# Two-layer encoder trunk on 8 cores: convolution's first block inside the third input tile, and the second feed-forward's activations split in parts

## The diff under test

The projection of block 2 is cut in its two halves: TensorE takes the first, then the convolution of block 0, then the second half, then the convolution of block 1. In the second feed-forward ScalarE writes the high part of the normed activations straight from the norm, in 8 pieces; VectorE writes the low part in 8 pieces; GpSimd writes the full value (`act_f`), which only the residual needs. The first split group (`up_first`) takes all its products with the high part ahead of those with the low part. Chunks 4 to 7 of the feed-forward are split ahead of the norm, where 4 and 5 were; chunks 8 and later are split in another order against the first groups' gates, with a lead that starts at 8 chunks and grows by one a group to 12.

```diff
@@ -382,6 +382,9 @@
         IN_WIDE = NF
         PRE_DVE = 4
         PRE_RANK = [0, 1, None, 2]
+
+        def lead(g):
+            return min(HIGHS, 7 + g)
 
         def pre_of(n):
             return pre_own if n == 3 else pre_wide
@@ -861,14 +864,14 @@
                             ins.then_inc(y_ps, 1)
                     ins.then_inc(used, 1)
 
-            def wide_tiles(n, base, g, first):
+            def wide_tiles(n, base, g, first, parts=(0, 1)):
 
                 if g not in (0, 1, IN_WIDE, IN_WIDE + 1):
                     if g < IN_WIDE:
                         pe.wait_ge(wide_hid, g - 1)
                     else:
                         pe.wait_ge(glu_done, g - IN_WIDE - 1)
-                for part in range(2):
+                for part in parts:
                     weights = raw_chunk(base + part)
                     for k in range(NK):
                         if first and part == 0:
@@ -905,8 +908,14 @@
                 pe.wait_ge(block_out, b + 1)
                 return mm(MEAN[:, 0:OWN], ones[:], conv[:, b, :], start=b == 0, stop=b == NK - 1)
 
-            for b in range(1, NK):
-                wide_tiles(1, IN_CHUNK + 2 * b, IN_WIDE + b, b == 1)
+            wide_tiles(1, IN_CHUNK + 2, IN_WIDE + 1, True)
+            wide_tiles(1, IN_CHUNK + 4, IN_WIDE + 2, False, (0,))
+            convolve(0)
+            wide_tiles(1, IN_CHUNK + 4, IN_WIDE + 2, False, (1,))
+            convolve(1)
+            block_mean(0)
+            for b in range(3, NK):
+                wide_tiles(1, IN_CHUNK + 2 * b, IN_WIDE + b, False)
                 convolve(b - 1)
                 if b >= 2:
                     block_mean(b - 2)
@@ -921,6 +930,7 @@
             def turn_residual():
 
                 pe.wait_ge(hid_done, 1)
+                pe.wait_ge(act_f_done, NK)
                 for h in range(2):
                     for k in range(4):
                         ins = nc.tensor.transpose(bank[6 + h][:, tok[k]], act_f[:, 4 * h + k, :], ident[:])
@@ -928,8 +938,6 @@
 
             def up(g):
 
-                if g == 1:
-                    pe.wait_ge(act_lo_done, 1)
                 if g >= 3:
                     pe.wait_ge(hid_done, g - 1)
                 for kk in range(NK // 2):
@@ -939,6 +947,21 @@
                                        w_hi[:, halves[k % 2]], w_lo[:, halves[k % 2]], k == 0, k == NK - 1)
                     ins.then_inc(used, 1)
 
+            def up_first():
+
+                for k in range(NK):
+                    pe.wait_ge(act_hi_done, k + 1)
+                    w_hi, w_lo = chunk(FFN1_CHUNK + FIRST_RAW + k // 2)
+                    mm(bank[1][:], act_hi[:, k, :], w_hi[:, halves[k % 2]], start=k == 0, stop=False)
+                    mm(bank[1][:], act_hi[:, k, :], w_lo[:, halves[k % 2]], start=False, stop=False)
+                for k in range(NK):
+                    pe.wait_ge(act_lo_done, k + 1)
+                    c = FFN1_CHUNK + FIRST_RAW + k // 2
+                    ins = mm(bank[1][:], act_lo[:, k, :], high_ring[:, high_slot(c), halves[k % 2]],
+                             start=False, stop=k == NK - 1)
+                    if k % 2:
+                        ins.then_inc(used, 1)
+
             def turn_group(g):
 
                 pe.wait_ge(hid_done, g + 1)
@@ -948,10 +971,10 @@
                     ins = nc.tensor.transpose(bank[4 + g % 2][:, tok[b]], gate[:, g % 2, tok[b]], ident[:])
                 ins.then_inc(turn_ps, 1)
 
-            for g in range(1, GROUPS):
+            up_first()
+            for g in range(2, GROUPS):
                 up(g)
-                if g >= 2:
-                    turn_group(g - 1)
+                turn_group(g - 1)
                 if g == 2:
                     turn_residual()
 
@@ -1211,15 +1234,13 @@
             for m in range(NK):
                 act.wait_ge(gained, gained_before(2) + m + 1)
                 activate(act_3[:, m, :], conv[:, m, :], ACT.Silu, bias=cols[:, C_CB + m:C_CB + m + 1]).then_inc(act_done, 1)
-            high(chunk_item(FFN1_CHUNK + FIRST_RAW + 2))
+            high(chunk_item(FFN1_CHUNK + 2 * FIRST_RAW))
             squared(3, z)
             strip_rows(3)
             for k in range(NK):
                 act.wait_ge(gained, gained_before(3) + k // 4 + 1)
                 b = C_LB + 2 * NK + k
-                activate(act_f[:, k, :], z[:, k, 0:OWN], ACT.Identity, bias=cols[:, b:b + 1]).then_inc(act_f_done, 1)
-            act.wait_ge(act_f_done, NK)
-            copy(act_hi[:], act_f[:]).then_inc(act_hi_done, 1)
+                activate(act_hi[:, k, :], z[:, k, 0:OWN], ACT.Identity, bias=cols[:, b:b + 1]).then_inc(act_hi_done, 1)
 
             def residual_rows():
                 act.wait_ge(turned_ps, 1)
@@ -1232,16 +1253,17 @@
                 copy(hid_hi[:, 2 * g:2 * g + 2, :], bank[4 + g % 2][:, 0:WIDE].rearrange("p (k n) -> p k n", k=2)
                      ).then_inc(hid_hi_done, 1)
 
-            high(chunk_item(FFN1_CHUNK + 2 * FIRST_RAW))
+            high(chunk_item(FFN1_CHUNK + 2 * FIRST_RAW + 2))
             act.wait_ge(early_scaled, 3)
             for m in range(2):
                 ins = activate(early[:, 0, m, :], early[:, 0, m, :], ACT.Silu, bias=early_bias[:, m:m + 1])
             ins.then_inc(early_gate, 1)
-            high(chunk_item(FFN1_CHUNK + HIGHS))
+            high(chunk_item(FFN1_CHUNK + 12))
             act.wait_ge(hid_done, 1)
+            act.wait_ge(act_f_done, NK)
             copy(hid_hi[:, 0:2, :], early[:, 1]).then_inc(hid_hi_done, 1)
             for g in range(1, GROUPS):
-                high(chunk_item(FFN1_CHUNK + 4 * g + HIGHS))
+                high(chunk_item(FFN1_CHUNK + 4 * g + lead(g)))
                 wait_used(act, FFN1_CHUNK + 4 * g + 3)
                 if g >= 3:
                     act.wait_ge(turn_ps, g - 2)
@@ -1563,15 +1585,18 @@
             v.wait_ge(block_out, NK)
             centre(2, conv)
             gain_conv()
-            low(chunk_item(FFN1_CHUNK + FIRST_RAW + 2))
+            low(chunk_item(FFN1_CHUNK + 2 * FIRST_RAW))
             v.wait_ge(resid_done, NK)
             added(3, resid, 1.0)
             centre(3, z)
             gain_first(3, C_LG + 2 * NK)
             gain(3, z)
-            v.wait_ge(act_hi_done, 1)
-            tt(act_lo[:], act_f[:], act_hi[:], sub).then_inc(act_lo_done, 1)
-            low(chunk_item(FFN1_CHUNK + 2 * FIRST_RAW))
+            for k in range(NK):
+                v.wait_ge(act_hi_done, k + 1)
+                b = C_LB + 2 * NK + k
+                stt(out=act_lo[:, k, :], in0=z[:, k, 0:OWN], scalar=cols[:, b:b + 1], in1=act_hi[:, k, :],
+                    op0=ALU.add, op1=sub).then_inc(act_lo_done, 1)
+            low(chunk_item(FFN1_CHUNK + 2 * FIRST_RAW + 1))
             wait_used(v, FFN1_CHUNK + FIRST_RAW - 1)
             for m in range(4):
                 ps = bank[6 + m // 2][:, WIDE * (m % 2):WIDE * (m % 2) + OWN + 1]
@@ -1595,11 +1620,11 @@
                 tt(hid_lo[:, 2 * g:2 * g + 2, :], bank[4 + g % 2][:, 0:WIDE].rearrange("p (k n) -> p k n", k=2),
                    hid_hi[:, 2 * g:2 * g + 2, :], sub).then_inc(hid_lo_done, 1)
 
-            low(chunk_item(FFN1_CHUNK + 11))
+            low(chunk_item(FFN1_CHUNK + 12))
             v.wait_ge(hid_hi_done, 1)
             tt(hid_lo[:, 0:2, :], early[:, 1], hid_hi[:, 0:2, :], sub).then_inc(hid_lo_done, 1)
             for g in range(1, GROUPS):
-                low(chunk_item(FFN1_CHUNK + 4 * g + 11))
+                low(chunk_item(FFN1_CHUNK + 4 * g + min(lead(g), HIGHS - 1)))
                 v.wait_ge(gate_done, g)
                 tt(gate[:, g % 2, :], bank[g % 2][:, WIDE:2 * WIDE], gate[:, g % 2, :], ALU.mult
                    ).then_inc(hid_done, 1)
@@ -1759,6 +1784,10 @@
             lay_bias(3)
             gain_last(3)
             roots(R_NORM + 3, OWN)
+            for k in range(NK):
+                pool.wait_ge(gained, gained_before(3) + k // 4 + 1)
+                b = C_LB + 2 * NK + k
+                G.tensor_scalar(act_f[:, k, :], z[:, k, 0:OWN], cols[:, b:b + 1], None, ALU.add).then_inc(act_f_done, 1)
             pool.wait_ge(ln_var, 1)
             G.tensor_tensor(ln_root[:, 0:1], mean_var[:, 0, 1:2], minus_half[:, 0:1], ALU.pow).then_inc(ln_rooted, 1)
```

## What the kernel has to compute

```python
# layer 0: attention, then feed-forward; layer 1: convolution module, then feed-forward
def conformer_conv_mixer(x, w_in, b_in, dw, dw_b, ln_g, ln_b, w_out, b_out):
    h = x @ w_in + b_in
    h = h[..., :D] * jax.nn.sigmoid(h[..., D:])
    h = lax.conv_general_dilated(h, dw[:, None, :], (1,), [(15, 15)], ..., feature_group_count=D) + dw_b
    h = layer_norm(h, ln_g, ln_b)
    h = jax.nn.silu(h)
    return h @ w_out + b_out

def swiglu_ffn(x, w1, w3, w2):                  # D = 1024, D_FF = 2816
    return (jax.nn.silu(x @ w1) * (x @ w3)) @ w2

for i in range(2):
    h = mixer(x)                                # attention or convolution
    x = layer_norm(ALPHA * x + h, ln_g[i, 0], ln_b[i, 0])
    f = swiglu_ffn(x, ffn_w1[i], ffn_w3[i], ffn_w2[i])
    x = layer_norm(ALPHA * x + f, ln_g[i, 1], ln_b[i, 1])
```

## The kernel as it stood

| what | value |
|---|---|
| time, three runs | 562.52, 565.45, 647.67 us, median 565.45 |
| the profiled execution's own time | 562.95 us |
| its span, slowest core (core 3) | 561.1 us (558.4 to 561.1 over the cores) |
| TensorE matmuls busy | 535.4 us, 95% |
| VectorE busy | 258.3 us, 46% |
| ScalarE busy | 196.6 us, 35% |
| GpSimd busy | 102.2 us, 18% |
| chain that ended last | TensorE 82%, VectorE 9%, ScalarE 3%, DMA 3%, issue 2% |

### One profiled run, no edit

The page is one execution under the profiler, slowest core; times in us unless marked ns, Lnnn a source line. Parts: engine busy times, 40 slices in busy tenths (PEclk is TensorE's granted clock), DMA queues, the critical chain, the costliest instruction groups (busy, mean ns, idle before and its releaser), DMA issues.

```text
span 561.1 us, 9895 instructions; the slowest of 8 cores (558.4 to 561.1 us)
## 1 busy us (share of the span) xinstructions
PE 535.4 (95%) x4070; PEld 485.2 (86%) x4070; DVE 258.3 (46%) x554; ACT 196.6 (35%) x394; POOL 102.2 (18%) x133
## 2 busy tenths in 40 slices
PE   7899998999999999999999999998999989999995
PEld 6778886888888798999999999988997977888894
DVE  3324976766666423200000000046444249999774
ACT  3223574443433211200000100035435148987740
POOL 1122321709333422221220000031001020000000
PEclk8999999999999999999999999999999998999999
DMA  7894121103000089997877777744443867999601
GB/s 227 289 282 152 55 72 41 38 3 112 1 1 2 1 282 300 336 351 257 239 245 243 246 244 252 236 141 155 153 151 114 270 203 220 312 326 350 233 0 37
DMA packets 28267, 100.65 MB, mean 179 GB/s; under 512 B 3392, under 2 KB 3648, under 8 KB 28224
## 3 DMA queue, kind: packets, MB, share of 16 engines
q1 hardware_dynamic: 27360, 98.71, 54.2%
q0 software_dynamic: 288, 1.05, 0.5%
q10 hardware_dynamic: 576, 0.28, 0.2%
HBM read 99.50 MB, written 0.52 MB: 178 GB/s over the span
## 4 chain that ended last, share of the span: by engine, by line
PE 82%; DVE 9%; ACT 3%; DMA 3%; issue 2%; SPq 1%; DVEq 0%
PE bank L876 21%; PE st_ps L858 11%; PE st_ps L642 6%; PE bank L465 4%; PE bank L749 4%; PE bank L747 4%; PE bank L748 4%; PE bank L680 3%; DMA wq_f<-wq 3%; PE bank L451 3%; PE st_ps L900 2%; PE bank L616 2%; PE bank L453 2%; PE bank L452 2%; PE bank L659 2%; DVE low L1278 2%
## 5 line engine op out<-in xcount | busy, mean ns | idle before, releaser
L876 PE MATMUL bank<-act,raw 128*128 128x158 f32 x896 | 122.7, 298 | 0.2
L876 PEld LDWEIGHTS bank<-act,raw 128*128 128x128 f32 x896 | 121.2, 189 | 1.0 <-issue 0.8
L1278 DVE TENSOR_TENSOR low<-raw,high_ring 128x1024 fp32r<-128x1024 f32 x62 | 71.6, 1214 | 2.9 <-ACT high_ring L1008 2.9
L1008 ACT CAST high_ring<-raw 128x1024 fp32r<-128x1024 f32 x62 | 60.3, 1053 | 0.0
L1411 DVE TENSOR_REDUCE tile_max<-bank 128x1 f32<-128x512 f32 (+1 forms) x64 | 43.0, 683 | 20.1 <-PE bank L616 18.5
L858 PE MATMUL st_ps<-hid,raw 128*128 128x158 f32 x352 | 47.4, 297 | 0.0
L858 PEld LDWEIGHTS st_ps<-hid,raw 128*128 128x128 f32 x352 | 47.3, 190 | 0.0
L1524 DVE TENSOR_TENSOR hid<-bank,gate_s 128x158 f32<-128x158 f32 x21 | 6.8, 323 | 81.7 <-PE bank L876 81.7
L642 PE MATMUL st_ps<-qs_f,k_f 98*128 98x158 f32 x256 | 40.7, 300 | 1.4 <-ACT qs_f L1095 0.6
L642 PEld LDWEIGHTS st_ps<-qs_f,k_f 98*128 98x128 f32 x256 | 37.5, 190 | 4.8 <-ACT p_f L1106 2.6
L465 PE MATMUL bank<-wkv_f,raw 128*128 128x288 f32 x128 | 34.2, 424 | 2.5 <-DMA raw<-xt 2.5
(11 more groups left out here) (229 smaller groups left out, 903.7 us busy)
## 6 DMA issues: line engine op xcount, KB each, us to landing
raw<-chunks SPq DMA_DIRECT2D x164, 512.0 KB, 5.1
raw<-xt SPq DMA_DIRECT2D x8, 512.0 KB, 17.0
uq_f<-uq SPq DMA_DIRECT2D x8, 384.0 KB, 8.7
raw<-ukv SPq DMA_DIRECT2D x4, 512.0 KB, 11.4
wq_f<-wq SPq DMA_DIRECT2D x2, 768.0 KB, 14.6
wkv_f<-wkv SPq DMA_DIRECT2D x2, 576.0 KB, 8.4
gb<-rows_in POOLq DMA_DIRECT2D x2, 512.0 KB, 4.8
out_rows<-res SPq DMA_DIRECT2D x2, 256.0 KB, 2.1
```

The costliest lines, as they stand in the source:

```text
L876: ins = mm(wide_bank(g, part)[:, wide], weights[:, tok[k]], (act_1, act_2)[n][:, k, :], start=k == 0, stop=k == NK - 1)
L1008: ins = copy(h, r)
L1278: ins = tt(l, r, h, sub)
```

## Forecast, written ahead of the run

TensorE was taken to bound the kernel, so only its waits could be won: 1.5 us at the convolution plus 5 at the second feed-forward, 6.5 us off some 564, so 557.5 us (1.2%), range 554 to 562.

## Measured

Faster: a run takes 1.3% less time than it did.

The kernel after takes 556.84 us (median of 6 runs, 555.31 to 557.7), the kernel before 564.86 us (median of 6 runs, 562.47 to 647.67); the ratio is 0.9865, with a 95% interval of 0.9829 to 0.9900. By the medians that is 8.0 us, by the ratio 7.6 us. Some executions ran at a lower TensorE clock on part of the chip, the 647.67 us one and most of the experiments' among them, so the ratio leaves them out and the experiments are read from stretches of the trace behind the place where that was lost.

A forecast was written before the change was run, and what follows sets the result against it.

The forecast's parts named there:

- the forecast side: Whole kernel: within 2% of the time before, chance 0.93; faster by over 2% had 0.05, slower 0.02.
- half a tile covers the wait: Convolution start: half of block 2's projection, about 2.15 us, covers TensorE's 1.55 us idle time; about 1.5 us won.
- The step that later blocks have slack: Convolution: nothing takes back the 1.5 us; block 1's strips are done at 385.2, TensorE comes near 386.7.
- the wait of 2.35 us for the low activations goes: Second feed-forward: high pieces end at 460.1, just when TensorE gets there, so its 2.35 us wait goes.
- VectorE's queue of splits held up the first gate: Second feed-forward: four splits of 4.54 us and the gate delay the second group's turn; mended, first gate ready near 468.
- 3.7 us for the low pieces: Second feed-forward: 16 products with the high pieces, 0.23 to 0.24 us each, give VectorE 3.7 us more.
- the strongest way to the other side: Shorter lead of splits leaves TensorE waiting for chunks, half a microsecond or more in ten groups; gives back 6.5 us and more.
- The 567 us put on it: Whole kernel time if the shorter lead makes TensorE wait for chunks and VectorE's small pieces are slower than forecast.
- The feed-forward's term: Second feed-forward: TensorE reaches the point of 476.4 about 5 us earlier, the 2.35 us wait included.
- The forecast's own steps: Second feed-forward: first group ends near 465.7, second near 471.3, against the point of 476.4; about 5 us earlier.
- begin the split group at 460.1 us: Second feed-forward: high pieces end at 460.1, just when TensorE gets there to start its products with them.

## Looking back

### Why the prediction was right

The time ended on the forecast side, within the range of 554 to 562 us and within the 2% that was given a chance of 0.93; the forecast win of 6.5 us (557.5 us) compares with 7.2 us in the spans and 7.6 us by the measured ratio of 0.9865 (interval 0.9829 to 0.9900).

Times "from the root copy" are counted on each core from VectorE's copy of the second norm's roots (`root_wide<-bank`), which lies ahead of all that the change touches.

**Main cause.** The change removes waits of TensorE, the engine that bounds the kernel, at two places, and TensorE's work stays what it was (535.4 us busy before, 534.0 after). 5.6 of the 7.2 us come from the start of the second feed-forward, where TensorE had waited 2.35 us for the low activations and then 1.1 to 2.1 us for a gate behind VectorE's splits, and 1.6 us from the start of the convolution, where it had waited 1.55 us. With the feed-forward part alone the first turned group came 5.6 us earlier than before, with the convolution part alone 1.6 us, with both 7.2 us, and what was ahead there was still ahead at the end of the span.

**Convolution: half a tile covers the wait.** Forecast 1.5 us, measured 1.62 us. TensorE had stood idle for 1.55 us until block 0's strips were there; 48 projection records now run through where 32 did, and the first convolution follows with no idle time in front. The forecast had half a tile at 2.15 us from a tile of 4.3 us in later blocks; in the trace before those tiles take 4.41 us (390.59 to 395.00 us on core 3), so half is 2.2 us, and it still covers the wait. The step that later blocks have slack held as well: block 1's strips were done at 386.88 us (384.44 + 2.44) and its convolution began at 388.44.

**Feed-forward: two causes, one behind the other.** It was forecast that the wait of 2.35 us for the low activations goes and that behind it VectorE's queue of splits held up the first gate, in all 5 us; measured 5.57 us. Both causes are real:
- With the activations written and split whole again and the first group's products in the old order, but the chunks' splits in the new order, the wait of 2.35 us came back and the turn came 2.6 us later on the cores that kept their clock.
- With the activations in pieces but the splits in the old order, the turn came 4.3 us later, with a wait of 2.1 us for the gate and two shorter ones for chunks (0.5 and 0.6 us).

From the other side, with the convolution part in place: the first turned group stood at 100.8 us after the root copy with neither part, at 99.5 us with the pieces alone, at 97.9 us (cores that kept their clock) or 99.3 to 99.5 us (the others) with the new split order alone, and at 95.2 us with both. The two costs sum to 6.9 us and not to 5.6, because with both in place the turn is set by VectorE's queue alone, whatever TensorE waited for earlier: the cores of the kernel before reached it at the same 102.4 us from the root copy with a wait for the gate of 1.1 to 1.3 us or of 2.1 us.

The forecast gave VectorE 3.7 us for the low pieces by taking the 16 products with the high part first. By the rows after, that reordering was not needed: the low pieces were done one by one from 458.16 to 460.81 us, 0.33 us each, while in the old order TensorE, starting at 459.92, would have come to the first near 460.4 and to the last near 465.2. That is an estimate from these rows; no run tried the pieces with the old order.

**The queue has slack, and then it has none.** In the change the gate is done on VectorE at 468.26 us and TensorE turns the group at 470.91. Three more splits ahead of the gate (the old lead) take 3.49 us against that slack of 2.65 us and cost 0.8 us at the turn; splitting two chunks fewer ahead of the norm costs 1.0 us; both together cost 4.3 us. That the shorter lead would starve TensorE later, the strongest way to the other side, did not happen: in the trace after, no wait of TensorE on a split or a load stands between 455 and 555 us, VectorE taking 1.15 us a split (5.75 us for five) against the 1.4 us or so that a chunk is worth on TensorE. (The 567 us put on it was not worked out: half a microsecond in ten groups is 5 us, which alone does not give back 6.5.)

**What was mis-sized.** The feed-forward's term was 5 us and measured 5.57 us. The forecast's own steps give 5.1 (476.4 less 471.3), rounded down. It let TensorE begin the split group at 460.1 us, where the row before ends. With the feed-forward part alone the first product began 85.85 us after the root copy, which is 459.86 on the forecast's core, 0.24 us earlier; the trace after shows the same overlap (the row of 456.42 + 3.74 ends at 460.16, the next product begins at 459.92). The 48 products up to the turn then took 11.0 us and not 11.2. That makes 0.1 + 0.24 + 0.2 of the 0.57 us. The same overlap is why the wait of 2.35 us, put back, cost 2.6: the first product came at 86.82 us after the root copy and not at 84.22.

**What was not in it.** Nothing was said of TensorE's clock. Behind the wait for the low activations, core 3 of the kernel before ran at 0.50 of the full rate for 3 us, core 4 did not:

```profile
463.50:466.50 3.00, 3.00 (x8) 2.32 (x7) 2.31 (x10) 1.14 (x3) 0.00 (x0) 0.50 0.21 37
```

```profile
463.00:466.00 3.00, 3.00 (x15) 2.48 (x14) 2.33 (x10) 1.13 (x3) 0.00 (x0) 1.00 0.48 137
```

(3 us of TensorE with 8 products and with 15; the value behind GpSimd's busy time is the granted clock.) In the kernel before this cost nothing, since VectorE's gate came later than TensorE on both: core 3 waited 1.1 us for it, core 4 2.1 us, and both turned the group 102.4 us after the root copy. With the queue mended and the wait kept (activations whole, splits in the new order), it did cost: six cores turned the first group 1.4 to 1.6 us later than the two that kept their clock. So removing the wait is worth 2.6 us on a core that keeps its clock and 4.1 to 4.3 us on one that does not, and the slowest core sets the time.

### What to carry to other kernels

Where an engine off the bottleneck has a queue of preparatory work, look at what stands behind that queue when the bottleneck engine restarts: first the piece that the next wait hangs on, then as much lead as the slack allows. Price such a move by the slack at the wait and not by the work moved: of two moves that each look small when undone alone (0.8 and 1.0 us here) both undone cost 4.3 us. Cover a producer's latency with half of the next independent tile, and take the half that fits the wait (2.2 us for 1.55 us here). That a whole tile would have pushed something further down was not tried.

### What the runs showed of the hardware

A wait of TensorE of 2.1 to 2.4 us was enough for the granted clock to fall behind it on some cores, though not on all, in the same program and the same execution: on 5 of 8 cores behind the 2.35 us for the low activations in the kernel before, on 6 of 8 behind the same wait with the activations put back whole, and on 5 of 8 behind the 2.1 us for the gate with the old order of the splits. Behind a wait of 2.1 us for the gate in the kernel before it fell on none of the three cores that had one. Behind the waits of 0.7 and of 1.55 us it fell on no core. In the run with the old order of the splits, the stretch from 472 to 476 us, behind the wait for the gate, on core 3 and on core 1:

```profile
472.00:476.00 4.00, 4.00 (x18) 3.33 (x18) 4.00 (x4) 4.00 (x6) 0.00 (x0) 0.62 0.90 273
```

```profile
472.00:476.00 4.00, 3.98 (x23) 3.45 (x24) 4.00 (x4) 4.00 (x7) 0.00 (x0) 1.00 0.91 242
```

Core 3 was granted 0.62 of the full rate there and ended 1.6 us later than core 1, counted from the root copy (186.0 and 184.4 us). At the low level a product of 512 columns began every 0.42 to 0.43 us, at the full one every 0.227 us (1.2 and 2.4 GHz). The Trainium skill, page "TensorE: Matmul & The Clock Gate", section "Wait — 56ns, not 53.3ns?", gives 426.7 and 215.7 ns for that distance at the two clocks. The traces agree at the low clock and stand 0.011 us above the page at the full one.

GpSimd needed 6.22 us for the eight full activations of 128x128 (0.78 us each, from 0.60 to 1.53), against 0.385 us each for a similar operation of the same size in the kernel before (`resid`). VectorE's pieces overlapped only the first 3 us of that, and the longest one, 1.53 us, came after them. The residual's turn needs the full activations and came 7 us after the last (463.96 and 471.13 us); ScalarE's program holds the first group's hidden values for them too, contrary to "only the residual" in the description of the change, and wrote those at 465.51. So nothing waited; what slowed GpSimd was not tested.
